# Three semaphores for the tail's rows, a later load of one of them, and a shorter fill on TensorE

**Profile.** The page is one execution under the profiler, slowest core; times in us unless marked ns, Lnnn a source line. Parts: engine busy times, 40 slices in busy tenths (PEclk is TensorE's granted clock), DMA queues, the critical chain, the costliest instruction groups (busy, mean ns, idle before and its releaser), DMA issues.

```text
span 216.8 us, 3774 instructions; the slowest of 8 cores (215.0 to 216.8 us)
## 1 busy us (share of the span) xinstructions
PE 207.1 (96%) x1434; PEld 176.5 (81%) x1434; DVE 187.2 (86%) x392; ACT 99.6 (46%) x162; POOL 1.9 (1%) x9
## 2 busy tenths in 40 slices
PE   8999999999999999999999999999999999999950
PEld 8988888888999999744469999999997888886850
DVE  0787989999997699999999999786998999979953
ACT  3485778401859811052130100136667764758440
POOL 1000000100000000000000000000000000000000
PEclk9999999999999999999999999999999999999995
DMA  6999999999999389999988989899899999994002
GB/s 184 289 268 407 303 305 327 356 336 353 339 308 287 125 242 262 291 296 339 302 283 236 276 248 302 262 286 276 304 263 330 313 265 316 317 341 184 0 0 97
DMA packets 16866, 58.63 MB, mean 270 GB/s; under 512 B 1872, under 2 KB 2256, under 8 KB 16848
## 3 DMA queue, kind: packets, MB, share of 16 engines
q1 hardware_dynamic: 16704, 58.13, 85.1%
q10 hardware_dynamic: 144, 0.26, 0.4%
HBM read 57.86 MB, written 0.52 MB: 269 GB/s over the span
## 4 chain that ended last, share of the span: by engine, by line
PE 67%; DVE 17%; DMA 9%; ACT 3%; issue 2%; DVEq 0%; ACTq 0%; POOL 0%; SPq 0%; POOLq 0%
PE banks L1340 22%; PE banks L1352 10%; DMA ple_row<-in_ple_norm 9%; DVE ring_lo L750 8%; PE banks L1312 5%; PE banks L1314 5%; PE banks L1313 5%; PE banks L1379 3%; PE banks L1382 3%; PE banks L1385 3%; PE banks L1309 3%; PE banks L1427 3%; DVE cv L756 2%; PE banks L1411 2%; PE banks L1450 1%
## 5 line engine op out<-in xcount | busy, mean ns | idle before, releaser
L1340 PEld LDWEIGHTS banks<-hx,raw 128*128 128x128 f32 x576 | 65.1, 191 | 1.3 <-issue 1.1
L1340 PE MATMUL banks<-hx,raw 128*128 128x128 f32 (+1 forms) x576 | 65.9, 275 | 0.0
L750 DVE TENSOR_TENSOR ring_lo<-raw,ring_hi 128x1024 fp32r<-128x1024 f32 (+1 forms) x44 | 48.9, 1135 | 5.8 <-ACT ring_hi L514 5.5
L514 ACT ACTIVATE ring_hi<-raw 128x1024 fp32r<-128x1024 f32 (+1 forms) x44 | 41.7, 983 | 4.0 <-DMA raw<-in_w_units 2.8
L1352 PE MATMUL banks<-raw,hx 128*128 128x512 f32 x48 | 21.0, 594 | 0.0
L1352 PEld LDWEIGHTS banks<-raw,hx 128*128 128x128 f32 x48 | 9.0, 190 | 10.7 <-issue 10.5
L562 ACT ACTIVATE decay<-small 128x1016 f32<-128x1016 f32 x4 | 4.2, 1049 | 25.0 <-DVE rot L1085 15.0
L1312 PE MATMUL banks<-wu_hi,ring_hi 128*128 128x512 f32 x32 | 12.6, 392 | 0.0
L1314 PE MATMUL banks<-wu_hi,ring_lo 128*128 128x512 f32 x32 | 12.5, 390 | 0.0
L1313 PE MATMUL banks<-wu_lo,ring_hi 128*128 128x512 f32 x32 | 12.5, 389 | 0.0
L533 ACT ACTIVATE u_prior<-banks,rstd_u 128x512 f32<-128x512 f32 x7 | 4.3, 692 | 13.0 <-DVEq L960 13.0
(11 more groups left out here) (199 smaller groups left out, 376.6 us busy)
## 6 DMA issues: line engine op xcount, KB each, us to landing
raw<-in_w_units SPq DMA_DIRECT2D x87, 512.0 KB, 6.7
rows_x<-in_x_rows SPq DMA_DIRECT2D x8, 512.0 KB, 13.0
raw<-in_x_blocks SPq DMA_DIRECT2D x4, 512.0 KB, 10.3
raw<-in_x_slabs SPq DMA_DIRECT2D x3, 512.0 KB, 9.1
hx<-in_x_ext SPq DMA_DIRECT2D x1, 520.0 KB, 13.0
b_c<-in_b_blk SPq DMA_DIRECT2D x1, 512.0 KB, 6.3
post_row<-in_post_norm SPq DMA_DIRECT2D x1, 512.0 KB, 15.2
x_own<-in_x_nat SPq DMA_DIRECT2D x1, 512.0 KB, 17.4
```

The costliest lines, as they stand in the source:

```text
L514: S.activation(hi[:, cols], raw_piece(piece), ACT.Copy).then_inc(hi_done, 1)
L750: return V.tensor_tensor(o, a, b, op)
L1340: last = M.matmul(o[:, cols], w[:, at_k:at_k + P], moving(k), start=(k == 0), stop=(k == k_count - 1))
```

**Timings so far.**

- timed runs: 219.07 us median of 3 (218.09 to 243.01)
- profiled execution: 218.55 us, span of its slowest core (core 2) 216.8 us
- spans of the other cores: 215.4, 215.6, 216.6 (cores 0, 1, 3); 215.6, 215.6, 215.0, 215.1 (cores 4 to 7)
- busy share of the span: PE 96%, PEld 81%, DVE 86%, ACT 46%, POOL 1%
- granted TensorE clock, mean: 0.988 to 0.994
- DMA: 58.63 MB, mean 270 GB/s

**Reference program.**

```python
h = rms_norm(x, pre_norm)
u_ssm, g_ssm, xc, bc, cc, g_conv, r_ssm, r_conv = split(h @ w_in)
y = gelu(s5_ssm(u_ssm, ...))
y = y * sigmoid(y @ w_glu + b_glu) * silu(g_ssm)
z = bc * causal_dwconv(cc * xc, conv_w) * silu(g_conv)
merged = sigmoid(r_ssm) * (y @ w_ssm_out) + sigmoid(r_conv) * (z @ w_conv_out)
o = merged @ w_o
x = x + rms_norm(o, post_norm)
e = (p @ w_ple) * sigmoid(x @ w_ple_gate)
x = x + rms_norm(e, ple_norm)
```

**Modification.** The one semaphore `rows_loaded` becomes three, each waited for where its row is first used. The load of `ple_row` moves from ahead of the gate's third unit to behind all units. IN_WAIT goes from 6 to 2.

```diff
-    WARM_UP, IN_WAIT = 18, 6
+    WARM_UP, IN_WAIT = 18, 2
...
                 if u == ("ple", 0, 0):
                     sp.wait_ge(state_ready, KS)
-                    sp.dma_start(post_row[:], post_norm.partition_broadcast(P)).then_inc(rows_loaded, 16)
-                if u == ("gate", 0, 2):
-                    sp.dma_start(ple_row[:], ple_norm.partition_broadcast(P)).then_inc(rows_loaded, 16)
+                    sp.dma_start(post_row[:], post_norm.partition_broadcast(P)).then_inc(post_loaded, 16)
                 if u == ("ple", 1, 0):
-                    sp.dma_start(x_own[:], x_nat).then_inc(rows_loaded, 16)
+                    sp.dma_start(x_own[:], x_nat).then_inc(own_loaded, 16)
...
+            sp.dma_start(ple_row[:], ple_norm.partition_broadcast(P)).then_inc(ple_row_loaded, 16)
             for part, cols in enumerate(OUT_PARTS):
...
             lo_tail("gate", 0, 0)
-            dve.wait_ge(rows_loaded, 48)
+            dve.wait_ge(post_loaded, 16)
...
             run(inverse_rms_column(rstd_o[:], ssq_o[:, 0:1], ssq_o[:, 1:2]), second_product())
+            dve.wait_ge(own_loaded, 16)
             for part in range(len(X_PARTS)):
                 residual(part)
...
             lo_tail("gate", 1, 3)
+            dve.wait_ge(ple_row_loaded, 16)
             for part, cols in enumerate(PARTS):
```

More of the change, by code:

```diff
@@ L274, in build_block @@
         c_raw_loaded = sem("c_raw_loaded")
-        rows_loaded = sem("rows_loaded")
+        post_loaded = sem("post_loaded")
+        own_loaded = sem("own_loaded")
+        ple_row_loaded = sem("ple_row_loaded")
         pt_loaded = sem("pt_loaded")
```

**Forecast.** The prediction took a VectorE chain from the output projection to the gate as the bound, the slowest core giving the time: 218.6 us less 1.1 is 217.5 us, range 216.6 to 218.9.

**Outcome.** The kernel needs nearly the same time, 0.37% less.

The changed kernel takes 217.29 us (median of 22 runs) against 218.33 us (22 runs) for the kernel before. The ratio is 0.9963, with a 95% interval of 0.9946 to 0.9979: 0.8 us faster, between 0.5 and 1.2 (the medians of all runs lie 1.04 us apart). Forecast were 217.5 us and 1.1 us less.

A forecast was written before the change was run, and what follows sets the result against it.

The forecast's parts named there:

- VectorE waits for a load that it does not need yet, and x1 can come 1.14 us earlier: On the slowest core VectorE stands 1.38 us before `og` for the ple norm's row; without it x1 begins at 193.19.
- The six fill products would eat most of that: Before the slow core's transposes of x1: six fill products would hold them to 194.68; two end at about 193.7.
- The wait costs the slow cores, the fill the others: 1.1 us and 0.6 us: Gain between wo and the gate: 1.1 us on the slow cores, 0.6 us on the others.
- 218.6 us to start from: Time of the kernel before: 218.6 us, mean of two near-equal timed runs and the profiled one.
- The row, last in the queue, lands by 199, ahead of its use: Load of `ple_row`, moved last in the queue: should land by about 199, ahead of its use at 205.8.
- bring the gate's units earlier: In the load queue the gate's units come earlier, shifting the copies ahead of the transposes; no size given.
- A shorter fill might lower TensorE's clock, 226 us: TensorE idle before the transposes: granted clock halves over the gate's 11 us of products, about 226 us; chance 3 in 100.

**Why the prediction was right, and where a step of it missed.**

**The main cause.** Two delays stood side by side in front of the transposes of x1, and only the longer one counted: a fill of six products that nothing reads, which keeps TensorE from them until some 3.4 us after the second sum of squares of wo, and a wait for the row of the ple norm, which made x1 late on those cores where that row landed late. Measured from that sum of squares to the first output operation, this stretch took 20.41 to 20.42 us on most cores and up to 20.90 us on the late ones before, and 19.83 to 19.84 us on all eight after. The fill set the floor, 0.58 us; the wait added to it only where it made x1 more than 0.58 us late. With the fill of six put back into the changed kernel the stretch was 20.40 to 20.42 us on all cores. With the fill of two alone, and the single semaphore kept, it was 19.84 us on four cores but 20.46 to 21.02 us on four others, and the kernel gained nothing (ratio 1.0017, 0.9985 to 1.0048).

The spans of whole executions say the same:

| kernel | executions compared | mean span of a core | median of the slowest core's span |
|---|---|---|---|
| before | 15 | 215.7 | 216.4 |
| before, with the fill of two | 8 | 215.3 | 216.8 |
| changed, with the fill of six | 7 | 215.6 | 216.2 |
| changed, with the load of the ple row in its old place | 9 | 215.1 | 215.7 |
| changed | 20 | 214.9 | 215.5 |

The changed kernel's executions were run apart from the others; the kernel before took 218.2 us in the median both times. The shorter fill alone shortens the average core by 0.4 us and the slowest one not at all; the semaphores and the late load with the old fill leave nearly all of the time. Since the slowest core is the time, the gain needed the short fill together with the split semaphores.

**VectorE waits for a load that it does not need yet, and x1 can come 1.14 us earlier.** Right, within 0.1 us. On core 2, x1 began 3.18 us after the start of the read of the sum of squares before and 2.12 us after it with the change, 1.06 us less. The inverse root began 0.30 us after the start of that read and not the 0.22 us of the forecast.

**The six fill products would eat most of that.** Right in kind, too large in size. The forecast was that the fill holds the transposes of core 2 to 194.68. Before, they began at 194.87, in two groups as the parts of x1 appeared:

```profile
194.87 0.83 PE L1402 MATMUL banks<-ident,x 128*128 128x128 f32 x4 [0.20 <-DVE x L1254]
195.93 0.66 PE L1402 MATMUL banks<-ident,x 128*128 128x128 f32 x4 [0.23 <-DVE x L1254]
```

By that only 0.19 us would be left. With the fill of six kept and the wait gone, core 2's stretch is 20.42 us against 20.90, so 0.48 of the 1.06 us remain. Counted from the read of the sum of squares, the transposes then began at 3.37 us and not at 3.72, 0.35 us earlier; the fill's row spans 1.50 us, but they began 0.16 us before its end. The other 0.13 us came behind their start: they ran as one block of 1.04 us, and from their start to the first output operation it took 17.05 us, where it took 17.18 us before and in the changed kernel. So going from the fill of two to the fill of six starts the transposes 0.71 us later after x1 (1.25 in place of 0.54), and the end moves by 0.58 us only.

**The wait costs the slow cores, the fill the others: 1.1 us and 0.6 us.** This is the step that missed. The sizes were right for the two cores that were read (1.06 us on core 2, 0.59 on core 5), but the split was not. These are `og` on core 3 and then on core 4 of the kernel before:

```profile
190.39 0.69 DVE L1248 SCALAR_TENSOR_TENSOR og<-banks,post_row 128x512 f32<-128x512 f32 x1 [0.29 <-ACT junk L694]
190.97 0.69 DVE L1248 SCALAR_TENSOR_TENSOR og<-banks,post_row 128x512 f32<-128x512 f32 x1 [1.42 <-DMA ple_row<-in_ple_norm]
```

Core 3, the second slowest with a span of 216.6 us, did not wait for the load at all; it had only the fill to gain, 0.58 us. Core 4 waited 1.42 us and core 7 1.13 us, and both had the same 20.41 to 20.42 us as cores that did not wait, since the fill hid it. Taken core by core, the slowest core goes from 216.8 - 1.06 = 215.7 to core 3's 216.6 - 0.58 = 216.0, which makes the gain of that execution 0.8 us and not 1.1. The measured gain of the kernel is 0.8 us by the ratio, but its interval, 0.5 to 1.2, holds the 1.1 as well, so it is the cores that show the miss and not the total. Nor do the spans of two single executions settle it: the slowest core fell by 1.3 us, from 216.8 to 215.5. From the first output operation to the end of the span it took 4.75 and 4.74 us on cores 2 and 3 before, 4.15 to 4.43 on the other six, and 4.04 to 4.56 after, a stretch in which the change edits nothing.

**218.6 us to start from.** Too high: the median of 22 runs is 218.33 us. The gain of 1.1 us was above the 0.8 of the ratio, and the two errors partly cancel. With 0.8 us the same start would have given 217.8; that the forecast of 217.5 came within 0.2 us of the measured 217.29 is in part luck.

**The row, last in the queue, lands by 199, ahead of its use.** Right: issued at 179.6 us on core 2, it landed 17.3 us later, at about 196.9, and its first use is at 204.42 us:

```profile
L461 SPq DMA_DIRECT2D ple_row<-in_ple_norm x1: 680/680/680, 179.6 to 179.6; - x1
...
DMA to landing us min/median/max: 17.3/17.3/17.3
...
204.42 0.69 DVE L757 SCALAR_TENSOR_TENSOR e_gain<-e_val,ple_row 128x512 f32<-128x512 f32 x1
```

Moving it was also to bring the gate's units earlier. With the load put back ahead of them and all else kept, three of four readable cores were unchanged and one was 0.15 us longer, so this part is small or nothing there. But four of nine executions took 217.98 to 218.51 us, against one of twenty above 217.60 for the changed kernel. So the move seems to help in some executions; by what path is not shown.

**A shorter fill might lower TensorE's clock, 226 us.** It did not. The granted clock stayed at 1.00, the level of 2.4 GHz, over the gate's products, and it did so with no fill at all, where TensorE was idle for 0.51 us before the transposes. The 226 us came without a sum, and no run tests that price.

A word on splitting the semaphore: the Trainium skill, page "DMA: Bandwidth & Descriptors", section "Why a DMA increments its semaphore by 16 and not by 1", says that when two transfers in flight share one semaphore, the early completions of the later one can fill the count of the earlier. By that, lowering the one wait from 48 to 32 would not have told that the first two rows were in; a semaphore for each does. No run here shows such a mix-up.

**What to carry to other kernels.**

Where two delays end at the same operation, measure each core from a point ahead of both to the end, and take for each core the larger, not the one that the chain of waits names on the slowest core. A wait of 1.4 us can be worth nothing, and removing one of the two can be worth nothing for the kernel although it shortens half of the cores, as the shorter fill alone did here. When the time is that of the slowest of several cores, do the sum for the second slowest as well: it may not have the wait that is taken away.

**What the runs showed of the hardware.**

With one instruction stream and the loads out of the way, the stretch of some 20 us from the second sum of squares of wo to the first output operation repeats to 0.02 us on eight cores, so that a single profile resolves 0.15 us, where the whole kernel's ratio is known to about 0.0017 either way (0.4 us). Which cores get a load late changes between executions: cores 1, 2, 4 and 7 in one profile, 1, 2, 5 and 7 in another of the same order of loads, with waits from 1.13 to 2.03 us.
